# S5 inputs as stacks of 128 rows with four state buffers, and longer runs of modulation and gate slabs, in a one-core hybrid decoder layer

**Profile.** One profiled execution on the slowest core, in us unless ns is written; L12 is line 12 of the kernel. 1 busy time (PEld: TensorE's weight loads), 2 busy tenths in 40 slices (PEclk: granted clock), 3 DMA queues, 4 the chain that ended last, 5 costly groups with the idle time before them and its releaser, 6 DMA issues.

```text
span 1997.4 us, 37261 instructions
## 1 busy us (share of the span) xinstructions
PE 1916.8 (96%) x14666; PEld 1757.9 (88%) x14666; DVE 1152.7 (58%) x1573; ACT 818.3 (41%) x1107; POOL 392.5 (20%) x431
## 2 busy tenths in 40 slices
PE   4999999999999999899999899999999999999995
PEld 2878888888888999889999889999988899999995
DVE  4456666665554777867669666555854233433444
ACT  3423323322222544354444454776753233323342
POOL 1000000000000666656685470000100000000000
PEclk9999999999999999999999999999999999999998
DMA  9999999999998444333443445444448867777443
GB/s 388 375 391 358 354 355 351 360 347 344 351 359 346 140 141 131 117 118 125 149 128 109 140 132 163 164 161 163 149 169 317 291 257 269 267 287 256 163 149 125
DMA packets 132064, 472.51 MB, mean 237 GB/s; under 512 B 15424, under 2 KB 18432, under 8 KB 131920
## 3 DMA queue, kind: packets, MB, share of 16 engines
q1 hardware_dynamic: 125712, 448.38, 62.4%
q0 software_dynamic: 4480, 16.01, 2.2%
q10 hardware_dynamic: 1728, 6.07, 0.8%
HBM read 461.68 MB, written 8.72 MB: 236 GB/s over the span
## 4 chain that ended last, share of the span: by engine, by line
PE 85%; POOL 4%; issue 3%; DMA 3%; DVE 3%; ACT 1%; SPq 0%; POOLq 0%; DVEq 0%; ACTq 0%
PE m L428 18%; PE m L430 17%; PE m L429 17%; PE m L499 7%; PE m L501 7%; PE m L500 7%; PE aux L453 5%; DMA ada<-in_ada 3%; PE aux L602 2%; PE aux L570 1%; PE m L485 1%; PE aux L540 1%; PE m L486 1%; PE m L487 1%; POOL s_tmpp L1427 1%
## 5 line engine op out<-in xcount | busy, mean ns | idle before, releaser
L428 PE MATMUL m<-h_hi,w_hi 128*128 128x320 f32 x2560 | 805.2, 315 | 15.0 <-issue 12.4
L430 PE MATMUL m<-h_hi,w_lo 128*128 128x320 f32 x2560 | 792.7, 310 | 0.0
L429 PE MATMUL m<-h_lo,w_hi 128*128 128x320 f32 x2560 | 792.4, 310 | 0.0
L950 DVE TENSOR_TENSOR w_lo<-w_raw,w_hi 128x1024 fp32r<-128x1024 f32 x325 | 420.7, 1310 | 487.4 <-ACT w_hi L634 486.1
L634 ACT ACTIVATE w_hi<-w_raw 128x1024 fp32r<-128x1024 f32 x325 | 339.9, 1055 | 519.7 <-PE m L430 493.6
L428 PEld LDWEIGHTS m<-h_hi,w_hi 128*128 128x128 f32 x2560 | 482.1, 188 | 48.2 <-issue 40.3
L429 PEld LDWEIGHTS m<-h_lo,w_hi 128*128 128x128 f32 x2560 | 482.4, 188 | 0.8
L430 PEld LDWEIGHTS m<-h_hi,w_lo 128*128 128x128 f32 x2560 | 482.2, 188 | 0.0
L649 ACT ACTIVATE w_hi<-w_raw 128x1024 fp32r<-128x1024 f32 x131 | 138.6, 1059 | 359.8 <-PE m L501 326.9
L499 PE MATMUL m<-h_hi,w_hi 128*128 128x320 f32 x896 | 282.5, 315 | 0.0
L501 PE MATMUL m<-h_hi,w_lo 128*128 128x320 f32 x896 | 276.9, 309 | 0.0
(11 more groups left out here) (257 smaller groups left out, 1880.4 us busy)
## 6 DMA issues: line engine op xcount, KB each, us to landing
w_raw<-in_w SPq DMA_DIRECT2D x456, 512.0 KB, 4.6
ada<-in_ada SPq DMA_DIRECT2D x288, 512.0 KB, 6.5
gate_ring<-in_ada SPq DMA_DIRECT2D x96, 512.0 KB, 5.7
x_head<-in_x ACTq DMA_DIRECT2D x8, 640.0 KB, 12.6
x<-in_x POOLq DMA_DIRECT2D x8, 640.0 KB, 5.8
out_y<-x SPq DMA_DIRECT2D x6, 640.0 KB, 3.5
part_b<-b_x POOLq DMA_DIRECT2D x8, 344.0 KB, 6.5
pad_b<-part_b POOLq DMA_DIRECT2D x4, 688.0 KB, 5.7
```

The lines of the kernel that those rows point to most:

```text
L428: mm(out, w_hi, hi[:, k, :], start=k == 0, stop=False)
L429: mm(out, w_hi, lo[:, k, :], start=False, stop=False)
L430: last = mm(out, w_lo, hi[:, k, :], start=False, stop=k == nk - 1)
L950: tt(W_LO[:, c % RING], RAW[:, c % RING].rearrange("p (k n) -> p k n", k=2), W_HI[:, c % RING].bitcast(F32), SUB).then_inc(w_lo_done, 1)
```

**Old kernel.**

| | us |
|---|---|
| median of 3 runs (lowest, highest) | 1999.16 (1997.81, 2000.60) |
| the profiled execution | 1998.96 |
| its span | 1997.4 |
| PE busy | 1916.8 (96%) |
| DVE, ACT, POOL busy | 1152.7, 818.3, 392.5 |
| in the chain that ended last | PE 85%, POOL 4%, issue 3%, DMA 3%, DVE 3% |
| DMA | 472.51 MB, mean 237 GB/s |

**Reference program.**

```python
mod = c @ w_ada + b_ada
shift, scale, gate = jnp.split(mod, 3, axis=-1)
h = _rmsnorm(x, g_norm) * (1.0 + scale[:, None]) + shift[:, None]
a_b, a_c, a_x, a_g, b_x, b_g, c_u, c_g = _split_cols(h @ w_in)
...  # out_a: short gated conv; out_b: RG-LRU
u = c_u.reshape(bn, t_len, S5_G, S5_GROUP).astype(f32)
bu_re = jnp.einsum('gpi,btgi->btgp', bb_re, u)
bu_im = jnp.einsum('gpi,btgi->btgp', bb_im, u)
...
_, _, hr, hi = lax.associative_scan(_complex_combine, (ar, ai, bu_re, bu_im), axis=1)
y = (jnp.einsum('gip,btgp->btgi', s5_c_re, hr)
     - jnp.einsum('gip,btgp->btgi', s5_c_im, hi) + s5_d * u).reshape(bn, t_len, W_C)
y = jax.nn.gelu(y)
y = y * jax.nn.sigmoid(y @ w_glu + b_glu)
out_c = y * jax.nn.silu(c_g)
mixed = jnp.concatenate([out_a, out_b, out_c], axis=-1) @ w_out
x = x + gate[:, None] * mixed
```

**Change tried.**

**Head and gates.** The modulation has eight slots, `ada_75` to `ada_82`, and from slab 16 of the head on runs of eight slabs stand behind every fourth main slab (28 runs). The gate slabs stand in 24 runs of four, out of six slots.

**S5.** B's high and low parts are made in the head and written to DRAM (`b_parts`); u's are made in the unit before (`u_hi` on ACT behind slab 5, `u_lo` on DVE behind slab 6) and written too. SP reads them back as stacks of 4 x 32 = 128 rows, twelve DMAs per unit, and `s5_in_` is two matmuls on 128 rows. There are four state buffers, two of which lie in space whose content is saved (`c_kept`) and read back; `s5_out` is called once per unit, behind slab 1 of the next, the last behind the first slab of G. The copies of the convolution's last columns stand on ACT, ahead of the evictions. POOL's loop is written out, and gelu, silu and the high part of y stand elsewhere on ACT.

The register instructions are gone, and the operations stand in the same order. The diff, cut:

```diff
+        ADAX = [at(f"ada{n}", off, 4, CW) for n, off in enumerate((
+            o_act + NC_, o_act + NC_ + SLAB, o_b + NC_, o_b + NC_ + SLAB,
+            o_w + 3 * SLAB, o_w + (RING + 3) * SLAB, s, s + SLAB))]
...
+        HRI = [at(f"s5_h{i}_", off, 2, SW) for i, off in enumerate(
+            (s + 4232, o_ct, o_b + 4 * SW, o_b + 6 * SW))]
...
+        ADA2 = [at(f"gate{n}", off, 4, CW) for n, off in enumerate(
+            (s, s + SLAB, s + 2 * SLAB, s + 3 * SLAB, o_s5h0, o_act + 28 * T))]
...
+        pairs_after = {n: [q for q in range(len(spread)) if spread[q | 1 if q < 24 else q | 3] == n] for n in range(N_H)}
...
-            return n % 6, n // 6 + 1, n - 5
+            return n % 8, n // 8 + 1, n - 7
...
+        gate_behind = {}
+        for p_, places in enumerate(((8, 11, 14, 18, 21, 24, 28, 31), range(3, 32, 4), range(3, 32, 4))):
+            for i, c in enumerate(places):
+                gate_behind[32 * p_ + c] = 32 * p_ + 4 * i
...
+            def b_parts_out(i):
+
+                sp.wait_ge(bb_ready, i + 1)
+                for n, part in enumerate((BBH, BBL)):
+                    sp.dma_start(b_parts[i, n].rearrange("p c u n -> p c (u n)"), part[:].bitcast(F32)).then_inc(bb_out, 16)
+            def b_stack_in(u):
+
+                for n in range(4):
+                    for c in range(2):
+                        sp.dma_start(BS[32 * n:32 * n + 32, :, c, :].bitcast(F32), b_parts[u // 2, n // 2, :, c, u % 2].rearrange(
+                            "(j r) n -> r j n", r=32)).then_inc(stack_in, 16)
+            def u_stack_in(u):
+
+                sp.wait_ge(u_out, 32 * (u + 1))
+                for n in range(4):
+                    sp.dma_start(SS[32 * n:32 * n + 32].bitcast(F32), u_parts[u, n % 2].rearrange(
+                        "(j r) w -> r j w", r=32)).then_inc(stack_in, 16)
...
-            for n in range(ADA_0, ADA_0 + 6):
+            for n in range(ADA_0, ADA_0 + 8):
...
+                if n in (2 * HSL + 1, 3 * HSL + 1, 4 * HSL + 1, 5 * HSL + 1):
+                    b_parts_out(n // HSL - 2)
                 for q in pairs_after[n]:
-                    for m in (ADA_0 + 6 + 2 * q, ADA_0 + 6 + 2 * q + 1):
+                    for m in (ADA_0 + 8 + 2 * q, ADA_0 + 8 + 2 * q + 1):
...
+                w_in(m)
+                u, c = divmod(m - N_H, SPG)
+                if m == N_H + 1:
+                    u_parts_out(0)
+                if m == N_H + 3:
+                    sp.wait_ge(part_out[0], 32)
+                    sp.wait_ge(bb_out, 32 * 4)
+                    sp.wait_ge(ada_used, ADA_END[-1])
+                    b_stack_in(0)
+                    u_stack_in(0)
+                if u < N_A - 1 and c == 14:
+                    u_parts_out(u + 1)
+                if 0 < u < N_A and c == 1:
+                    sp.wait_ge(bu_done, 4 * u + 1)
+                    b_stack_in(u)
+                    u_stack_in(u)
...
+            for m in range(N_O * SPG - 8):
+                sp.wait_ge(w_lo_done, SLAB_O + RING + m + 1)
+                sp.dma_start(RAW[:, m % RING], a["w"][SLAB_O + 8 + m]).then_inc(w_landed[m % RING], 16)
+                if m in gate_behind:
+                    for n in range(gate_behind[m] + 6, min(gate_behind[m] + 10, 3 * KT)):
+                        gate_in(n)
...
             def s5_in_(u, j):

                 if j == 0:
-                    pe.wait_ge(bbu_ready, u + 1)
+                    pe.wait_ge(stack_in, 16 * 12 * (u + 1))
                 pe.wait_ge(bu_used, 4 * u + j + 1)
-                r = slice(32 * j, 32 * j + 32)
                 for n in range(2):
-                    out = A0[n][:, 0:SW]
-                    mm(out, BBU_HI[r, n, :], UU_HI[r, :], start=True, stop=False)
-                    mm(out, BBU_HI[r, n, :], UU_LO[r, :], start=False, stop=False)
-                    last = mm(out, BBU_LO[r, n, :], UU_HI[r, :], start=False, stop=True)
+                    last = mm(A0[n][:, 0:SW], BS[:, j, n, :], SS[:, j, :], start=True, stop=True)
                 last.then_inc(bu_done, 1)

+            def s5_out(u):
+
+                pe.wait_ge(cc_ready, u + 1)
+                pe.wait_ge(y_sum, u + 1)
+                pe.wait_ge(hs5_done, 4 * u + 4)
                 for n in range(2):
-                    for par in range(2):
-                        j = 2 * pair + par
-                        last = mm(A0[2][32 * j:32 * j + 32, 0:SW], CC[:, n, j, :], HRI[par][:, n, :],
+                    for j in range(4):
+                        last = mm(A0[2][32 * j:32 * j + 32, 0:SW], CC[:, n, j, :], HRI[j][:, n, :],
                                   start=n == 0, stop=n == 1)
                 last.then_inc(y_done, 1)
...
                     if c == 1 and u > 0:
-                        s5_out(u - 1, 1)
+                        s5_out(u - 1)
                     if c in (1, 3, 6, 9):
                         s5_in_(u, c // 3)
-                    if c == 8:
-                        s5_out(u, 0)
-            s5_out(N_A - 1, 1)
...
+                    if g == 0 and c == 0:
+                        s5_out(N_A - 1)
...
+            for j in range(6):
+                for c in group_o(j):
+                    if SPG * j + c in gate_behind:
+                        n0 = gate_behind[SPG * j + c]
+                        for n in range(n0, n0 + 4):
+                            gate_slab(n)
...
+                if l == 14:
+                    act.wait_ge(bb_sum, i + 1)
+                    fn(BBH[:], BBR[:, :, 0:SBW], ACT.Copy).then_inc(bb_hi_done, 1)
...
+            def u_hi(u):
+
+                if u > 0:
+                    act.wait_ge(u_out, 32 * u)
+                fn(UU_HI[:], CST[:, u, :], ACT.Copy).then_inc(uu_hi_done, 1)
...
-                        if c == 3:
-                            act.wait_ge(bu_done, 4 * u + 1)
-                            fn(UU_HI[:], CST[:, u, :], ACT.Copy)
-                            fn(BBU_HI[:], BB[:, u], ACT.Copy).then_inc(bbu_hi_done, 1)
                         hi(nb, c)
+                        if c == 5 and u < N_A - 1:
+                            u_hi(u + 1)
...
-                            act.wait_ge(hs5_done, 4 * u + j + 1)
-                            act.sem_inc(act_passed, 1)
-                            angles(j % 2, 4 * u + j + 2)
+                            if 4 * u + j + 2 < 4 * N_A:
+                                act.wait_ge(hs5_done, 4 * u + j + 1)
+                                angles(j % 2, 4 * u + j + 2)
...
+                        if u == N_A - 1 and c == 17:
+                            act.wait_ge(gelu_done, 1)
+                            act.wait_ge(gelu_rows, 2)
+                            for i in range(3):
+                                y_hi(i)
...
                             act.wait_ge(conva_done, h + 1)
+                            if h > 0:
+                                act.wait_ge(out_a, 16 * h)
+                            fn(STG_A[:, :, :, 0], PADA[:, :, TP:PA:DS + 2], ACT.Copy)
+                            fn(STG_A[:, :, :, 1], PADA[:, :, TP + 1:PA:DS + 2], ACT.Copy).then_inc(staged_a, 1)
                             act.wait_ge(staged_a, h + 1)
...
+                if l == 15:
+                    dve.wait_ge(bb_hi_done, i + 1)
+                    tt(BBL[:], BBR[:, :, w], BBH[:].bitcast(F32), SUB).then_inc(bb_ready, 1)
+
+            def u_lo(u):
+
+                dve.wait_ge(uu_hi_done, u + 1)
+                tt(UU_LO[:], CST[:, u, :], UU_HI[:].bitcast(F32), SUB).then_inc(uu_lo_done, 1)
...
-                        if c == 3:
-                            dve.wait_ge(bbu_hi_done, u + 1)
-                            tt(UU_LO[:], CST[:, u, :], UU_HI[:].bitcast(F32), SUB)
-                            tt(BBU_LO[:], BB[:, u], BBU_HI[:].bitcast(F32), SUB).then_inc(bbu_ready, 1)
                         lo(nb, c)
+                        if c == 6 and u < N_A - 1:
+                            u_lo(u + 1)
...
-            with pool.Fori(0, 2) as h:
-                st.enter(h, 4 * (4 * 6 - 1))
+            wait(hdv_free, UNITS - HALF)
+            pool.dma_start(c_kept, SG[:, 4:8, :]).then_inc(kept_out, 16)
+            for h in range(2):
                 wait(ag_done, h + 1)
                 pad_a(h)
                 for m in range(4):
                     u = 4 * h + m
-                    wait(y_done, 2 * u + 1)
+                    wait(y_done, u + 1)
                     pool.dma_start(CC[:], a["s5c"][u]).then_inc(cc_in, 16)
                     for j in range(4):
                         t = 4 * u + j
                         par = j % 2
                         qr, qi, cos, sin = Q[par][:, 0, :], Q[par][:, 1, :], TCOS[par][:], TSIN[par][:]
-                        if m == 2 and j == 3:
-                            wait(conva_done, h + 1)
-                            copy(STG_A[:, :, :, 0], PADA[:, :, TP:PA:DS + 2])
-                            copy(STG_A[:, :, :, 1], PADA[:, :, TP + 1:PA:DS + 2]).then_inc(staged_a, 1)
```

(53 more changed lines are left out.)

181 lines of the change are left out of this document (95 added, 86 removed).

**After the run.** The edit saved 2.5% of the run time.

The changed kernel takes 1949.53 us in the median of four runs (1947.87 to 1950.58), the kernel before 1998.53 beside it: a ratio of 0.9752, 95% interval 0.9736 to 0.9769. Its profiled execution has a span of 1948.8 us, 48.6 less than before. The forecast was 1947.

A forecast was written before the change was run, and what follows sets the result against it. PE was taken to bound head and S5. Breaks 9.2 and 7.9, the head's start 1.0 and S5's net 34.5 made 52.6 off 1998.96, about 1947 us; range 1932 to 1960, eight in ten 1921 to 1973.

The forecast's parts named there:

- Breaks: Head and gates: each modulation or gate run pays .33 us once for changing shape; fewer runs give 9.2 and 7.9.
- the doubt whether a run of eight pays it once: Head and gates: if part of the .33 grows with the run, the gain is down to half of each.
- the 1.0 booked: Start of the head: a run's slabs are asked for later relative to weight slabs, gaining 1.0 us (-1.3 to +2.6).
- Work taken from PE: S5: cheaper input calls save 24.8 and 5.7 us, eight output calls fewer 11.4; together 41.8, or 31 if shape change stays.
- the 58.9: S5, unit 1: PE's work from call to call falls by 5.2 us, from 64.1 to 58.9.
- What is late next: S5 unit ends: PE's bank waits for ACT's eviction behind POOL's last state; 1.4 us in unit 1, new waits 34.6 in all.
- the 2.0 taken in proportion: S5, unit 0: half clock behind a wait of 4.4 us, scaled from the row of 6.2 us; together 6.4.
- PE waits 6.1, with 2.9 of half clock: S5, units 2 and 6: POOL's tile j = 3 behind a late scan releases at +57.8; 9.0 us each, 18.0 together.
- PE wants its bank at +51.7: S5: the next unit's first matmul comes 7.2 us ahead of its call, so PE wants the bank 51.7 us after the call.
- 69.1 wanted: S5 gain if nothing new held PE: 41.8 work, 20.9 waits and 6.4 half clock, 69.1 us.
- The 1.0 for the convolution's copies on ACT: S5, units 2 and 6: copies of the convolution's last columns just ahead of the evictions cost 1.0 us (0 to 4.6).
- The late stacks: Rival, S5: twelve stack loads per unit, one behind the other on SP, take 38.4 us against 24 of lead; 2048, 4%.

The follow-up runs named there:

- experiments 1 and 5: 1: the changed kernel with the head's modulation runs back at four slabs, 1957.84 us; 5: `a_angle` with the head's first run of eight cut in two, 1929.97 us.
- `a_angle`: The changed kernel with ACT's angle that waits for a unit's last state moved behind the eviction of the four banks; 1933.45 us, ratio to before 0.9671.
- `c_noconv`: `a_angle` with only the last operation of each short convolution piece left in units 2 and 6, output not as the reference asks; 1913.42 us in one run.
- `c_act`: `a_angle` with the head's first run of eight cut in two, the convolution's first tap on ACT and DVE's multiplication a slab earlier; 1928.03 us, ratio to before 0.9645.
- `d_mul`: `c_act` with DVE's convolution multiplication straight out of PSUM at the end of units 1 and 5, replacing ACT's copies; 1922.64 us, ratio to before 0.9629.

**Why the prediction was right, step by step.**

**Breaks.** .33 per run held: 2.07 and 3.79 measured, and the doubt whether a run of eight pays it once is answered. The gates gave 7.1 of 7.9, .6 of the rest is one wait for a gate slab. In the head 28 x (2 x 2.07 - 3.79) = 9.8 came from breaks and some 3 from fewer waits on modulation slabs (4.8 to 1.9 us), more than the 1.0 booked; 3.8 went to a wait of which nothing was foreseen, DVE's at 134.6 (experiments 1 and 5). That would be some 9; the stage gave 9.9, which the head's scatter of about 1 us allows. Its 9.9 against 10.2 is so partly luck.

**Work taken from PE.** 41.8 forecast; by the calls' measured costs 25 x .98 + 7 x .78 + 8 x 1.42 = 41.3. Unit 1 without waits, 59.0 us in `a_angle`, bears out the 58.9.

**What is late next.** POOL's chain in unit 1, the first operation, two behind it, the last, and its waits for sine tables there:

```profile
719.40 0.89 POOL L1521 TENSOR_TENSOR s_h__121<-q,cos 128x328 f32<-128x328 f32 x1 [5.03 <-DVE q L1258]
720.26 1.88 POOL L1522 TENSOR_TENSOR s_tmpp<-q,sin 128x328 f32<-128x328 f32 x1
722.22 1.04 POOL L1523 TENSOR_TENSOR s_h__121<-s_h__121,s_tmpp 128x328 f32<-128x328 f32 x1
...
762.93 0.90 POOL L1526 TENSOR_TENSOR s_h__124<-s_h__124,s_tmpp 128x328 f32<-128x328 f32 x1
```

```profile
POOL cos L1483 <- ACT sin L802: 1.4, 4, 0.4
```

It begins 7.2 us behind the call and ends at +51.7 (forecast 51.0); the waits for sines fell from 3.3 to 1.4 (forecast 1.5 off, 1.9 measured). The gaps of .18 are .08 now (722.22 - 720.26 - 1.88), so 18 x .10 = 1.8 went, which the prediction added up to 1.9. Its operations took 41.8 us instead of 39.5, 2.3 more where .8 was put on; the chain ends only .7 late because the sines and a start .3 earlier cover the rest of this miss. PE waited 1.6, 1.7 and 1.6 us in units 1, 4, 5 against 1.4. In unit 0 it waited 3.7 against 4.4, but with 3.0 of half clock behind it, not the 2.0 taken in proportion; unit 3 was 6.9 in all against 5. `a_angle` shows that in these units the mechanism is the one named, the angle ahead of the eviction.

**Units 2 and 6: the size right, the cause wrong.** The step "PE waits 6.1, with 2.9 of half clock", on POOL's tile behind a late scan, failed. PE waited 3.8, 1.4 and .3 us in unit 2 for w_lo, because DVE was full, with 2.8 of half clock behind the first of them; with the slow matmul at each wait that is the 8.9 us by which the unit is longer than the 59.0 of `a_angle`, against 9.0. `a_angle`, where no angle holds the eviction, left the first and third of these waits and lengthened the second to 2.4; `c_noconv` took them away. The chain of the forecast was there all the same. The scan of tile j = 3 and POOL's last operation on it:

```profile
820.58 0.81 DVE L1258 TENSOR_TENSOR_SCAN q<-s_coef,q 128x328 f32<-128x328 f32 x1
...
827.16 0.95 POOL L1526 TENSOR_TENSOR s_h__124<-s_h__124,s_tmpp 128x328 f32<-128x328 f32 x1
```

They end at +48.4 and +55.1 from the call, where +49.0 and +55.7 were forecast. What failed is the other side of the comparison, that PE wants its bank at +51.7: it had been held so long by w_lo that the next unit's call came at +67.9, and it then waited for no bank. Both limits start from the convolution ahead on DVE, so two causes of nearly one size stood side by side; that the sizes are so near is luck. The prediction saw the convolution ahead of the scan on DVE and did not ask what else stands behind it there.

**The sum.** From 69.1 wanted and 31.6 got, new waits and half clock came to 37.5 us against 34.6, which is the 3 us by which A and G fell short: unit 0 gave 6.7 (6.4), units 1, 4 and 5 about 1.9 each (1.4), unit 3 6.9 (5), units 2 and 6 17.8 (18.0), and w_lo in unit 0 and y_lo some 1 more (as parts these come to 38). The 1.0 for the convolution's copies on ACT was no wait of its own, as these units end without a wait for a bank. The late stacks were no danger: each load landed in 3.3 us (B) or 3.8 (u) in the median, overlapping, and 14 to 18 us of cover were left.

**What to carry to other kernels.**

When work is taken from the bounding engine, follow every engine that hands something to it through one period, each with its own total; the chain that was late before is only one candidate, and here the fullest engine was another. Moving work off that engine need not bring what the moved operations cost: in `c_act` the others grew. Look at what stands ahead of a release on its engine: one instruction moved behind four evictions was worth 16 us, a third of what the whole change brought. Taken together the small moves (angle, head's first run, tap on ACT, product out of PSUM) make `d_mul`, 1922.64 us, which beats both kernels.
